# Two single-use weight buffers, outer buffers freed one at a time, and a router activation tile in two blocks

**Profiler page.** The page is one execution under the profiler, slowest core; times in us unless marked ns, Lnnn a source line. Parts: engine busy times, 40 slices in busy tenths (PEclk is TensorE's granted clock), DMA queues, the critical chain, the costliest instruction groups (busy, mean ns, idle before and its releaser), DMA issues.

```text
span 1384.6 us, 21994 instructions
## 1 busy us (share of the span) xinstructions
PE 1344.2 (97%) x9081; PEld 763.4 (55%) x9081; DVE 556.2 (40%) x906; ACT 412.7 (30%) x636; POOL 42.2 (3%) x35
## 2 busy tenths in 40 slices
PE   9899999999999999999999999999999999999997
PEld 8644444443334458888888877764444444334443
DVE  5813222232222246566665665552322323222223
ACT  5611111111101136665656565531111111111112
POOL 1200000000000000000000000110000000000000
PEclk9999999999999999999999999999999999999999
DMA  9999999999999999644545444579999999999997
GB/s 361 406 421 421 419 421 421 426 427 428 428 428 423 421 394 384 209 157 156 179 141 193 152 152 152 183 263 421 420 421 421 421 426 428 427 428 428 424 420 269
DMA packets 86657, 481.80 MB, mean 348 GB/s; under 512 B 6462, under 2 KB 6672, under 8 KB 47412
## 3 DMA queue, kind: packets, MB, share of 16 engines
q1 hardware_dynamic: 85988, 477.50, 85.7%
q10 hardware_dynamic: 432, 2.65, 0.5%
q0 software_dynamic: 160, 0.52, 0.1%
HBM read 478.56 MB, written 2.10 MB: 347 GB/s over the span
## 4 chain that ended last, share of the span: by engine, by line
issue 53%; PE 34%; DMA 7%; DVE 3%; POOL 1%; ACT 1%; SPq 1%; POOLq 0%; ACTq 0%; DVEq 0%
PE ps L1789 13%; PE ps L1597 7%; DMA ring<-in_moe_w_up 6%; PE ps L1827 5%; PE ps L1678 2%; PE ps L1843 2%; PE ps L1754 1%; PE ps L1755 1%; POOL head_rs L625 1%; DMA bias_row<-in_moe_b_rt 1%; DVE ws L1024 1%; PE ps L1882 1%; PE ps L1816 0%; DVE ps L1354 0%; DVE resid L1357 0%
## 5 line engine op out<-in xcount | busy, mean ns | idle before, releaser
L1789 PE MATMUL ps<-ring,xg 128*64 128x512 f32 x1664 | 388.2, 608 | 19.8 <-DMA ring<-in_moe_w_up 15.4
L1597 PE MATMUL ps<-ws,xs 128*128 128x512 f32 x1632 | 383.8, 393 | 2.6 <-DVE ws L1027 1.1
L1597 PEld LDWEIGHTS ps<-ws,xs 128*128 128x128 f32 x1632 | 304.0, 189 | 70.9 <-DVE ws L1027 3.6
L1789 PEld LDWEIGHTS ps<-ring,xg 128*64 128x64 f32 x1664 | 123.0, 139 | 255.0 <-issue 254.7
L1827 PE MATMUL ps<-ring,hidT 128*64 128x512 f32 x832 | 184.6, 595 | 0.0
L1027 DVE SCALAR_TENSOR_TENSOR ws<-ring,vecs,ws 128x512 fp32r<-128x512 f32 x192 | 134.3, 747 | 87.5 <-ACT ws L646 87.5
L1221 DVE TENSOR_TENSOR y_lo<-ps,y_hi 64x512 fp32r<-64x512 f32 x112 | 77.1, 688 | 191.6 <-ACT y_hi L710 188.9
L646 ACT ACTIVATE ws<-ring,vecs 128x512 fp32r<-128x512 f32 x192 | 127.3, 715 | 83.1 <-PE ps L1597 83.0
L1201 DVE TENSOR_TENSOR resid<-resid,ps 128x512 f32<-128x512 f32 x112 | 72.0, 684 | 170.8 <-PE ps L1755 170.8
L701 ACT ACTIVATE silu_g<-ps,slot_scale 64x512 f32<-64x512 f32 x28 | 19.1, 684 | 402.3 <-PE ps L1789 402.3
L710 ACT ACTIVATE y_hi<-ps 64x512 fp32r<-64x512 f32 x112 | 66.3, 592 | 209.2 <-PE ps L1827 207.2
(11 more groups left out here) (199 smaller groups left out, 825.0 us busy)
## 6 DMA issues: line engine op xcount, KB each, us to landing
ring<-in_moe_w_gate SPq DMA_DIRECT2D x72, 1024.0 KB, 13.9
ring<-in_moe_w_up SPq DMA_DIRECT2D x72, 1024.0 KB, 14.7
ring<-in_moe_w_down SPq DMA_DIRECT2D x72, 1024.0 KB, 15.0
ring<-in_moe_w_gate SPq DMA_DIRECT2D x24, 2048.0 KB, 15.7
ring<-in_moe_w_up SPq DMA_DIRECT2D x24, 2048.0 KB, 20.1
ring<-in_moe_w_down SPq DMA_DIRECT2D x24, 2048.0 KB, 18.5
ring<-in_w_kv SPq DMA_DIRECT2D x32, 1024.0 KB, 5.7
ring<-in_w_q SPq DMA_DIRECT2D x16, 1024.0 KB, 5.4
```

What stands on the lines that cost most here:

```text
L1597: last = mm(ps[:, bank + t, :], xs[:, px, k, cols], ws[:, b, pw, j, :], start=(first and j == 0 and n == 0), stop=(last_unit and j == 1 an ...
L1789: last = mm(ps[CAP * h:CAP * h + CAP, b, :], xg[:, b, k, :], both[h][:, j, :], start=(k == 0), stop=(k == KD - 1))
```

**Timings so far.**

| | before |
|---|---|
| median of 3 runs | 1384.12 us (1383.57 to 1386.93) |
| span of the profiled execution | 1384.6 us |
| TensorE busy | 1344.2 us (97%) |
| VectorE, ScalarE busy | 556.2 us (40%), 412.7 us (30%) |
| moved by DMA | 481.80 MB, mean 348 GB/s |
| DMA busy, in tenths, 40 slices | 9999999999999999644545444579999999999997 |

**Reference program.**

```python
for i in range(DEPTH):
    if i < N_A_LAYERS:
        h = h + pool_mixer(rmsnorm(h, norm_mix[i]), pool_w[i], pool_scale[i])
    else:
        k, v = shared_kv(h, kv_norm, w_kv, k_norm)
        h = h + stick_breaking_layer(rmsnorm(h, norm_mix[i]), k, v, w_q[j], q_norm[j], w_o[j])
    h = h + hier_moe(rmsnorm(h, norm_ffn[i]), ...)

# hier_moe: gate (T, 16) is zero but for the two experts of a token
h = jax.nn.silu(jnp.einsum("td,edf->tef", xt, w_gate)) * jnp.einsum("td,edf->tef", xt, w_up)
y = jnp.einsum("tef,efd->td", h * gate[:, :, None], w_down)
```

**Modification.** Two places of 8 KB (`early`) lie over the first half of the high and of the low part of `xs`. Each holds one load of a layer, load 6 and load 7, and isn't filled again; what the experts write there later is rearranged. The round after that is one of 17 places again: load 19 follows load 0, load 24 load 5, and load 25 load 8. The loads over `ws` wait for the last unit that used their own buffer. `xr` shrinks to two blocks of four row tiles, used in turn, so that the load over its second half waits no more for the router; in layer 1 it is issued first of all. The order of issue is changed accordingly. The round of outer places still covers the first two pairs.

```diff
+EARLY = 2
-EXTRA_USES = [sum(1 for m in range(AHEAD) if m % WIDE == SLOTS + j) for j in range(EXTRA)]
+FIRST = WIDE + EARLY
+EARLY_LOADS = (6, 7)
+ROUND = [m for m in range(FIRST) if m not in EARLY_LOADS]
+BEFORE = {m: m - WIDE if m - FIRST >= WIDE else ROUND[m - FIRST] for m in range(FIRST, AHEAD)}
+OLD_XR = 18
+ISSUE_ORDER = [[0, 1, 2, 3, 4, 5, 8, 9, 10, 11, 12, *EARLY_LOADS, 13, 14, 15, 16, 17, OLD_XR],
+               [OLD_XR, 0, 1, 2, 3, 4, 5, 8, 9, 10, 11, 12, *EARLY_LOADS, 13, 14, 15, 16, 17]]
...
-        xr = at(56 * KB, "xr", [P, KD, SEQ])
+        xr = at(56 * KB, "xr", [P, 8, SEQ])
...
+        early = [at(16 * KB * j, f"early{j}", [P, 2048]) for j in range(EARLY)]
...
+        EXTRA_BUFS = [extra[:, j, :] for j in (1, 2, 0, 3, 4)] + [early[j][:, :] for j in range(EARLY)]
+        LAST_UNITS = (UNIT_ATT, UNIT_O + 8 * NBLK)
+        XS_HALF_READ = (4, UNIT_O + 8 * (NBLK - 1) + 4)
+        def last_use(l, b):
+            return max(u for u in range(LAST_UNITS[l]) if u % UNIT_BUFS == b) + 1
...
-                for m in range(AHEAD):
+                for m in ISSUE_ORDER[l] + list(range(FIRST, AHEAD)):
                     e, part = m // SLOTS, m % SLOTS
                     if m in EXTRA_OF:
                         j, use = EXTRA_OF[m]
                         if use:
-                            sp.wait_ge(slot_read, NPAIR * PAIR_SLOTS * l + m - WIDE + 1)
-                        elif j == 0:
-                            sp.wait_ge(unit_used, (UNIT_ATT, UNIT_O + 8 * NBLK)[l])
+                            sp.wait_ge(slot_read, NPAIR * PAIR_SLOTS * l + BEFORE[m] + 1)
+                        elif j < WS_EXTRA:
+                            sp.wait_ge(unit_used, last_use(l, (1, 2, 0)[j]))
                         elif j == WS_EXTRA:
                             sp.wait_ge(route_mm, 4 * l + 1)
-                        row = extra[:, j, :]
+                        elif j >= EXTRA:
+                            sp.wait_ge(unit_used, XS_HALF_READ[l])
+                        elif l:
+                            sp.wait_ge(xs_lo, 16 + 3)
+                        else:
+                            sp.wait_ge(resid_added, 8)
+                        row = EXTRA_BUFS[j]
...
-                nc.scalar.activation(xr[:, 4 * c:4 * c + 2, :],
+                nc.scalar.activation(xr[:, 4 * (c % 2):4 * (c % 2) + 2, :],
```

More of the change, by code:

```diff
@@ L40, with place_of, use_of @@
 AHEAD = PEELED * PAIR_SLOTS
-EXTRA_USES = [sum(1 for m in range(AHEAD) if m % WIDE == SLOTS + j) for j in range(EXTRA)]
+FIRST = WIDE + EARLY
+EARLY_LOADS = (6, 7)
+ROUND = [m for m in range(FIRST) if m not in EARLY_LOADS]
+BEFORE = {m: m - WIDE if m - FIRST >= WIDE else ROUND[m - FIRST] for m in range(FIRST, AHEAD)}
+def place_of(m):
+    while m in BEFORE:
+        m = BEFORE[m]
+    return ("early", EARLY_LOADS.index(m)) if m in EARLY_LOADS else ("ring", None) if m < SLOTS + EARLY else ("extra", m - SLOTS - EARLY)
+PLACES = {m: place_of(m) for m in range(AHEAD)}
+EXTRA_USES = [sum(1 for m in range(AHEAD) if PLACES[m] == ("extra", j)) for j in range(EXTRA)] + [1] * EARLY
+def use_of(m):
+    return 1 + use_of(BEFORE[m]) if m in BEFORE else 0
+OLD_XR = 18
+ISSUE_ORDER = [[0, 1, 2, 3, 4, 5, 8, 9, 10, 11, 12, *EARLY_LOADS, 13, 14, 15, 16, 17, OLD_XR],
+               [OLD_XR, 0, 1, 2, 3, 4, 5, 8, 9, 10, 11, 12, *EARLY_LOADS, 13, 14, 15, 16, 17]]
 MOE_SLOTS = NPAIR * PAIR_SLOTS - sum(EXTRA_USES)
@@ L142, in build @@
         scale_row = at(68 * KB, "scale_row", [P, 2, BLK])
-        xr = at(56 * KB, "xr", [P, KD, SEQ])
+        xr = at(56 * KB, "xr", [P, 8, SEQ])
+        xr_all = at(56 * KB, "xr_all", [P, KD, SEQ])
         parts = at(72 * KB, "parts", [P, 3, NT, D], BF16)
@@ L158, in build @@
         junk_att = at(88 * KB, "junk_att", [P, D])
-        xg = at(0, "xg", [P, 2, KD, CAP])
-        y_hi = at(8 * KB, "y_hi", [P, NBLK, BLK], F32R)
+        y_hi = at(0, "y_hi", [P, NBLK, BLK], F32R)
+        xg = at(8 * KB, "xg", [P, 2, KD, CAP])
         silu_g = at(16 * KB, "silu_g", [CAP, FF])
@@ L164, in build @@
         hidT = at(20 * KB, "hidT", [P, 2, KF, CAP])
-        pick = at(22 * KB, "pick", [P, NT, 2, CAP], BF16)
+        pick = at(31 * KB, "pick", [P, NT, 2, CAP], BF16)
         logitsT = at(24 * KB, "logitsT", [P, SEQ])
@@ L212, in build @@
         slot_loaded = [sem(f"slot_loaded{j}") for j in range(SLOTS)]
-        extra_loaded = [sem(f"extra_loaded{j}") for j in range(EXTRA)]
+        extra_loaded = [sem(f"extra_loaded{j}") for j in range(EXTRA + EARLY)]
         slot_read = sem("slot_read")
@@ L322, in build @@
         for m in range(NPAIR * PAIR_SLOTS):
-            if m < AHEAD and m % WIDE >= SLOTS:
-                EXTRA_OF[m] = (m % WIDE - SLOTS, m // WIDE)
+            if m < AHEAD and PLACES[m][0] != "ring":
+                kind, j = PLACES[m]
+                EXTRA_OF[m] = (EXTRA + j if kind == "early" else j, use_of(m))
             else:
@@ L1049, in router_rows @@
                 dve.wait_ge(turned, TURN_ROUTE[l] + 2 * c + 2)
-                nc.vector.tensor_copy(xr[:, 4 * c + 2:4 * c + 4, :],
+                nc.vector.tensor_copy(xr[:, 4 * (c % 2) + 2:4 * (c % 2) + 4, :],
                                       ps[:, turn_bank(l, c) + 1, :].rearrange("p (k t) -> p k t", k=2)).then_inc(xr_dve, 1)
@@ L1285, in moe @@
                         dve.wait_ge(over[l]["rows"], n + 1)
-                        nc.vector.tensor_tensor(xr[:, k:k + 4, t * P:(t + 1) * P],
+                        nc.vector.tensor_tensor(xr_all[:, k:k + 4, t * P:(t + 1) * P],
                                                 ps[:, n, :].rearrange("p (k s) -> p k s", k=4),
@@ L1633, in route_block @@
                     col = 20 * (KD * l + k)
-                    last = mm(ps[32 * j:32 * j + 32, 6, 0:SEQ], w_route[:, col:col + 32], xr[:, k, :],
+                    last = mm(ps[32 * j:32 * j + 32, 6, 0:SEQ], w_route[:, col:col + 32], xr[:, 4 * (c % 2) + j, :],
                               start=(c == 0), stop=(c == NBLK - 1))
@@ L1717, in loaded @@
                             pe.wait_ge(extra_loaded[j], 16 * (EXTRA_USES[j] * l + use + 1))
-                            return extra[:, j, :]
+                            return EXTRA_BUFS[j]
                         n = n0 + RING_OF[nth]
@@ L1939, in overflow @@
                                 for k in range(KD):
-                                    last = mm(ps[:, h, :], xr[:, k, t * P:(t + 1) * P], four(2 * (k // 4) + h)[:, k % 4, :],
+                                    last = mm(ps[:, h, :], xr_all[:, k, t * P:(t + 1) * P], four(2 * (k // 4) + h)[:, k % 4, :],
                                               start=(k == 0), stop=(k == KD - 1))
```

**Forecast.** The prediction took the weight stream to bound both expert stages, with TensorE only a little faster. Gains of 1.2 us in layer 0 and 1.1 us in layer 1 summed to 2.3 us, giving 1381.8 us, range 1379.3 to 1383.8.

**Effect.** Change in run time: +0.29%.

| | before | after |
|---|---|---|
| median | 1385.19 us (7 runs) | 1389.56 us (1387.27 to 1390.50, 7 runs) |
| ratio to before | | 1.0029, 95% interval 1.0020 to 1.0039 |
| span of the profiled execution | 1384.6 us | 1388.4 us |
| first release of a weight load in layer 1's experts | 931.11 us | 932.55 us |

The change made the kernel slower, by 0.29%. One run of the kernel before took 1926.28 us; it counts as slow, and the ratio compares the fast runs alone. Of the 3.8 us between the two spans 1.4 us are there at the first release in layer 1's expert stage; the other 2.4 us arise in that stage.

A forecast was written before the change was run, and what follows sets the result against it.

The forecast's parts named there:

- the next narrow place, 43 loads later: Layer 1's expert stage, 43 loads after load 25: old stream would run to 1058.1 us, waiting load released at 1057.03 us.
- TensorE's pace leaves 1.1 us of lead: Layer 1's expert stage: of about 2.2 us left after load 25's wait, 1.1 us survive the next narrow place.
- the dip of layer 0 at 65 us: Layer 0, 65 to 70 us: stream dips to 318 GB/s, losing about 1.2 us, which two more loads in hand cover.
- both expert stages are bound by the weight stream: Both layers' expert stages: weight loads set the time, 2.49 us per 1 MB at 420 GB/s, TensorE only a little faster.
- five microseconds are won at the entry and all but 2.2 given back: Layer 1's entry: at most two loads, 5.0 us, won; the stream stands still from 946.0 to 948.84 us, leaving about 2.2.
- the 0.3% that was given a chance of 0.75: Whole kernel: time within 0.3% of the kernel before, chance 0.75; faster had 0.20, slower 0.05.
- The way to a slower time that was named: Last output-projection weights: moved loads delay three by 2.5 us each, expert stage wins nothing, about 1389 us; slower had chance 0.05.

**Why the prediction was wrong.**

The forecast was a gain of 2.3 us; the kernel lost 4.4 us by the medians.

**The main cause.** With two places more in the first turn, the last turn of the first 48 loads ends without an outer place, and load 48, the first of the ring of 12, waits for the read of load 36 where it waited for load 34. TensorE reads load 36 only with the first gate and up block of the next expert, and the stream has run dry by then: it lost 1.9 us at 138 to 152 us and 4.5 us at 1004 to 1016 us. Giving loads 46 and 47 outer places again, and changing nothing else, took the standstills away and the time to 1384.38 us, 0.9994 of the kernel before. Taking those two places from the kernel before, with nothing of the change, brought the standstills and 1391.39 us, 1.0053.

**The step that failed.** The forecast went from load 25 straight to "the next narrow place, 43 loads later", which is load 68 (a narrow place is one where the stream waits for a read), and found that "TensorE's pace leaves 1.1 us of lead" there. It took the release times of the old queue as the new kernel's for every load from 25 on. For loads 25 to 47 the predecessor is the same, 17 loads back. For loads 48 to 59 the distance falls from 14 to 12, and the narrow place was load 48, which the old queue issues at 1006.37 us and the new one at 1012.96, after the longest wait there had grown from 10.0 to 15.2 us. The sum held nothing for this place, and it cost 4.5 us in layer 1 and 1.9 us in layer 0. The change's own table of predecessors stops at load 47; the rule for load 48 is not in the diff, but follows from which places the last turn uses.

**A term that was too large.** Of the 2.3 us forecast, 1.2 were the dip of layer 0 at 65 us, read from one execution (318 GB/s). The same stretch ran at 406 GB/s in the kernel before with only loads 46 and 47 put into the ring, and at 415 in the changed kernel without its early places. Against those the 423 of the changed kernel are worth at most 0.2 us.

**What was right.** That both expert stages are bound by the weight stream was right: TensorE had no more work, and the time followed the standstills of the stream. In layer 1 the forecast was that five microseconds are won at the entry and all but 2.2 given back, since load 25 waits for the same read in both kernels; the stream did stand still after 930 us (254 GB/s to 940 us). The kernel with loads 46 and 47 put back into outer places starts its releases at nearly the same time as the kernel before (930.97 and 931.11 us), so the two can be compared there. Between 820 and 1016 us its stream moved 290 GB/s for 286, about 0.8 MB or 2 us more. Between 1016 and 1100 us it ran at 415 and 414 GB/s for 421 and gave 1.3 us back, mostly around load 68, the place that the forecast named. What was left of layer 1's gain is then below one microsecond, and the ratio of 0.9994 (0.9984 to 1.0003) doesn't show it. The two early places bring nothing that these runs can tell: without them, and with the rest of the change, the kernel took 1384.27 us, 0.9995.

**What came out by luck.** The measured ratio of 1.0029 lies within the 0.3% that was given a chance of 0.75, but on the slow side and by a wait that the forecast did not have. The way to a slower time that was named is early loads that delay the output projection's weights, with 1389 us. The time came out there, but not for that reason: with the loads still moved, and only loads 46 and 47 put back into outer places, the first release in layer 1 came at 930.97 us, no later than before, and the time was that of the kernel before.

**What stays open.** In the trace of the changed kernel layer 1's first release came 1.4 us later than before. The shift is complete when layer 0's last four down loads are issued (480.67 us before, 482.06 after), so it arises in layer 0 with its experts. How the 1.9 us lost at the switch and smaller differences elsewhere add up to it wasn't traced. The change without its early places and the one with loads 46 and 47 put back are both a little under the kernel before, by less than the intervals of the runs can tell from nothing.

**What to carry to other kernels.**

When buffers are added to a rotation that later shrinks, write down for every load which read releases it, past the end of the rotation too: the distance at the switch depends on where the last turn stops, and two places more at the start became two fewer there. A prefetch that fills idle time in a stream is worth only the lead that survives the next place where the stream waits for its reader; look for all of these before counting it. A dip that a gain is counted from should stand in more than one execution: here it was nearly absent in another kernel that did the same up to that point. An experiment that takes the suspected wait out of the new kernel, and one that plants it alone in the old one, settle such a question together.
